# Output products of two mixers moved between the levels of a gated scan, with a new order in banded attention, cut GpSimd passes and one-pass expert weights

**Trace summary.** One profiled execution on the slowest core, in us unless ns is written; L12 is line 12 of the kernel. 1 busy time (PEld: TensorE's weight loads), 2 busy tenths in 40 slices (PEclk: granted clock), 3 DMA queues, 4 the chain that ended last, 5 costly groups with the idle time before them and its releaser, 6 DMA issues. The chain is left out here.

```text
span 4962.2 us, 59761 instructions
## 1 busy us (share of the span) xinstructions
PE 4250.6 (86%) x22943; PEld 2815.8 (57%) x22943; DVE 1981.2 (40%) x3727; ACT 1112.7 (22%) x2167; POOL 801.1 (16%) x811
## 2 busy tenths in 40 slices
PE   6997888968999798988869979997777494999996
PEld 4664555436887565556438867774555443444443
DVE  1224555144554223555254431204766714333332
ACT  1113344131111111334121111102543210011111
POOL 0110000302332111000202210004400101122221
PEclk8999999988999899999979989998998595999998
DMA  6114110368885414110189962104320013999997
GB/s 240 45 47 107 22 40 23 139 247 279 265 267 174 142 59 120 22 40 22 44 343 346 333 233 92 54 31 125 109 83 27 1 38 127 336 331 337 337 331 244
DMA packets 367328, 769.60 MB, mean 155 GB/s; under 512 B 60164, under 2 KB 136620, under 8 KB 365864
## 3 DMA queue, kind: packets, MB, share of 16 engines
q1 hardware_dynamic: 336936, 653.85, 37.9%
q0 software_dynamic: 24432, 90.30, 7.3%
q10 hardware_dynamic: 5712, 22.02, 1.1%
HBM read 650.60 MB, written 115.51 MB: 154 GB/s over the span
## 5 line engine op out<-in xcount | busy, mean ns | idle before, releaser
L3237 PE MATMUL bexp_gu<-bexp_wu,bexp_xT 128*128 128x512 f32 x1024 | 452.7, 595 | 7.6 <-DMA bexp_wu<-in_w_expert_up 4.5
L3237 PEld LDWEIGHTS bexp_gu<-bexp_wu,bexp_xT 128*128 128x128 f32 x1024 | 193.0, 191 | 239.0 <-issue 239.0
L3225 PE MATMUL bexp_acc<-bexp_wd,bexp_hid 128*128 128x512 f32 x512 | 225.1, 592 | 1.0 <-ACT bexp_hid L3179 1.0
L618 PE MATMUL p_ring<-p_hT,p_wc 128*128 128x256 f32 x1008 | 221.3, 382 | 5.1 <-DMA p_wc<-in_w_in 5.1
L618 PEld LDWEIGHTS p_ring<-p_hT,p_wc 128*128 128x128 f32 x1008 | 192.9, 192 | 32.1 <-issue 5.5
L626 PE MATMUL p_ring<-p_wt,p_hT 128*128 128x400 f32 (+2 forms) x480 | 170.8, 516 | 0.0
L2033 PE MATMUL l0exp_gu<-l0exp_xT,l0exp_wg 128*128 128x160 f32 x1024 | 156.0, 306 | 8.9 <-DVE l0exp_xT L2077 4.5
L3264 DVE TENSOR_SCALAR bexp_ex<-bexp_ex 128x512 f32<-128x512 f32 x32 | 15.8, 494 | 368.3 <-ACT bexp_ex L3191 368.3
L1108 PE MATMUL l0mla_scores<-l0mla_kT,l0mla_qT 96*128 96x512 f32 (+1 forms) x312 | 139.9, 536 | 21.2 <-DMA l0mla_qT<-RT 15.0
L3225 PEld LDWEIGHTS bexp_acc<-bexp_wd,bexp_hid 128*128 128x128 f32 x512 | 94.9, 190 | 108.9 <-issue 107.6
L2033 PEld LDWEIGHTS l0exp_gu<-l0exp_xT,l0exp_wg 128*128 128x128 f32 x1024 | 143.3, 192 | 19.0 <-issue 13.6
(11 more groups left out here) (665 smaller groups left out, 8281.5 us busy)
## 6 DMA issues: line engine op xcount, KB each, us to landing
bexp_wu<-in_w_expert_up SPq DMA_DIRECT2D x64, 2048.0 KB, 20.7
bexp_wd<-in_w_expert_down SPq DMA_DIRECT2D x32, 2048.0 KB, 7.9
l0exp_wg<-in_exp_w_gate SPq DMA_DIRECT2D x16, 2048.0 KB, 10.8
l0exp_wu<-in_exp_w_up SPq DMA_DIRECT2D x16, 2048.0 KB, 15.6
l0exp_wd<-in_exp_w_down SPq DMA_DIRECT2D x16, 2048.0 KB, 8.6
l1exp_wg<-in_exp_w_gate SPq DMA_DIRECT2D x16, 2048.0 KB, 9.2
l1exp_wu<-in_exp_w_up SPq DMA_DIRECT2D x16, 2048.0 KB, 14.2
l1exp_wd<-in_exp_w_down SPq DMA_DIRECT2D x16, 2048.0 KB, 10.9
```

Of the source, the lines that this page charges most:

```text
L618: mm = nc.tensor.matmul(out[:, i * PC:(i + 1) * PC], wc[:, k, b * 128:(b + 1) * 128], hT[ch % 2][:, k, :], start=(k == 0), stop=(k == KD - 1))
L3225: mm = nc.tensor.matmul(acc[c][:, :], hid[j][:, f, :], wd[j][:, f, c * 512:(c + 1) * 512], start=(f == 0), stop=(f == KF - 1))
L3237: mm = nc.tensor.matmul(gu[h][:, :], xT[j][:, k, :], wu[j][h][:, k, :], start=(k == 0), stop=(k == KD - 1))
```

**Starting point.**

| | before |
|---|---|
| median of 3 runs | 4965.96 us (4955.68 to 4968.99) |
| profiled execution, its own time | 4964.2 us |
| its span in the trace | 4962.2 us |
| TensorE (PE) busy | 4250.6 us, 86% |
| VectorE (DVE) busy | 1981.2 us, 40% |
| ScalarE (ACT) busy | 1112.7 us, 22% |
| GpSimd (POOL) busy | 801.1 us, 16% |
| granted TensorE clock, mean | 0.931 |

**Task.**

```python
# first block, each layer
b_l = swa_latent(q_l, k_l, v_l, k_c, v_c, sink_gr)         # window of 128 tokens each way, plus context
...
hid = jax.nn.silu(xg @ w_gate) * (xg @ w_up)               # per expert
y = (hid @ w_down) * top_aff[..., None]
xl = xl + g2 * zeros.at[idx].add(y)

# second block
def gla_scan(q, k, v, log_a, s0):                          # forward and backward over the tokens
    b = jnp.cumsum(ac, axis=2)
    a_intra = einsum(q * exp(b_t - b_s), k)                # causal
    o = a_intra @ v + (q * exp(b)) @ s
    s = exp(b_end) * s + (k * exp(b_end - b)).T @ v

ya = diff_attention(...)                                   # 512 wide
yb = gla_mixer(...)                                        # 256 wide: scans, norm, times silu(r)
yn = neighborhood_attention(...)                           # 256 wide
x = x + mod[:, 2] * (concatenate([ya, yb, yn]) @ w_out)
```

**Change tried.** It does six things. (1) In `spread_attention` with three score buffers (windowed and neighbourhood attention) there are three probability buffers, the exponential runs two units ahead instead of one, and the mix of a pair of units is issued in two halves. (2) In `choice_experts` the weight of the expert and the layer's gate are multiplied in one VectorE pass; before, ScalarE did the first and GpSimd the second. (3) GpSimd's passes in `diff_attention` and the bias preparation beside it are cut into pieces, and the first scaling of the queries goes to VectorE. (4) `gated_scans` keeps one set of four PSUM banks; factors are written in place. (5) In the other four banks the products of the differential and the neighbourhood attention with their rows of the output weights are made, in 32 steps of three matmuls between the scores; ScalarE takes each part, GpSimd weighs it with the gate and adds it to the residual `X`. (6) `mix_scans` takes the place of `mix_out`: it multiplies the two blocks of rows that are the scans' own.

```diff
 def spread_attention(...):
+    PARTS = 2 if NBUF > 2 else 1
-        prob = [sb(f"prob{j}", [128, NBLK * 128]) for j in range(2)]
+        prob = [sb(f"prob{j}", [128, NBLK * 128]) for j in range(NBUF)]
...
-                        if i == 0 and u % 2 == 0 and u:
-                            mix(u // 2 - 1)
-                mix(PT - 1)
+                        if i == 0 and u >= 2 and u % 2 < PARTS:
+                            mix(u // 2 - 1, u % 2)
+                for half in range(PARTS):
+                    mix(PT - 1, half)
...
-                exps(0)
+                for u in range(NBUF - 1):
+                    exps(u)
                 for u in range(U):
                     for g in range(len(groups(u))):
                         if by_act(u, g):
                             take(u, g)
-                    if u + 1 < U:
-                        exps(u + 1)
+                    if u + NBUF - 1 < U:
+                        exps(u + NBUF - 1)
...
 def choice_experts(...):
-                    for s in range(NS):
-                        nc.gpsimd.tensor_tensor(y[e % B][s][:, :], y[e % B][s][:, :], gt[s][:, :], ALU.mult).then_inc(gated, 1)
...
-                            nc.scalar.activation(y[j][s][:, at_y:at_y + n_y], acc[g % 3][cap * q:cap * (q + 1), 0:n_y], ACT.Copy,
-                                                 scale=aff[0:cap, e:e + 1]).then_inc(y_ready, 1)
+                            nc.vector.scalar_tensor_tensor(y[j][s][:, at_y:at_y + n_y], acc[g % 3][cap * q:cap * (q + 1), 0:n_y], aff[0:cap, e:e + 1],
+                                                           gt[s][:, at_y:at_y + n_y], ALU.mult, ALU.mult).then_inc(y_ready, 1)
...
 def diff_attention(...):
-                    nc.gpsimd.tensor_scalar(q[h % 2][:, :], q[h % 2][:, :], A_DK ** -0.5, None, ALU.mult).then_inc(q_scaled, 1)
+                    for at in range(0, SEQ, SEQ // 4):
+                        part = q[h % 2][:, at:at + SEQ // 4]
+                        nc.gpsimd.tensor_scalar(part, part, A_DK ** -0.5, None, ALU.mult).then_inc(q_scaled, 1)
...
+                V_.tensor_scalar(q[0][:, :], q[0][:, :], A_DK ** -0.5, None, ALU.mult).then_inc(first_scaled, 1)
...
 def gated_scans(...):
-        bank = [ps(f"bank{j}", [128, G_HEADS, 512]) for j in range(2)]
+        bank = ps("bank", [128, G_HEADS, 512])
+        acc = ps("acc", [128, 3, 512])
+        turnY = ps("turnY", [128, A_HEADS, 128])
...
+                def early(first, last):
+                    for step in range(first, last):
+                        n, s = divmod(step, 2)
+                        t, c = divmod(n, 2)
...
+                        if s == 0 and n >= 3:
+                            pe.wait_ge(part_taken, START + n - 2)
+                        for k in (6, 7, 0) if s == 0 else (1, 2, 3):
...
+                            mm = nc.tensor.matmul(acc[:, n % 3, :], lhs, wt[:, slot_of[k], c * 512:(c + 1) * 512], start=(k == 6), stop=(k == 3))
...
-                score(0)
-                score(1)
-                turn()
-                score(2)
+                early(0, 8)
+                score(0, 0)
+                early(8, 9)
+                score(0, 1)
+                early(9, 10)
+                score(1, 0)
+                early(10, 12)
+                score(1, 1)
+                early(12, 14)
+                turn(0)
+                early(14, 15)
+                turn(1)
+                early(15, 16)
+                score(2, 0)
+                early(16, 18)
+                score(2, 1)
+                early(18, 20)
                 update()
-                for lv in range(3, LV):
-                    score(lv)
+                early(20, 24)
+                score(3, 0)
+                early(24, 26)
+                score(3, 1)
+                early(26, 28)
+                score(4, 0)
+                early(28, 30)
+                score(4, 1)
+                early(30, 32)
+                for lv in range(5, LV):
+                    score(lv, 0)
+                    score(lv, 1)
...
+                def take_part(n):
+                    act.wait_ge(early_done, START + n + 1)
+                    if n >= 2:
+                        act.wait_ge(parted, START + n - 1)
+                    nc.scalar.activation(part[n % 2][:, :], acc[:, n % 3, :], ACT.Copy).then_inc(part_taken, 1)
...
+                def add_part(n):
+                    t, c = divmod(n, 2)
+                    cols = slice(c * 512, (c + 1) * 512)
...
+                    nc.gpsimd.tensor_tensor(part[n % 2][:, :], part[n % 2][:, :], gt[:, cols], ALU.mult).then_inc(weighed, 1)
+                    po.wait_ge(weighed, START + n + 1)
+                    x = X[:, NL + t, cols]
+                    nc.gpsimd.tensor_tensor(x, x, part[n % 2][:, :], ALU.add).then_inc(parted, 1)
...
                 for lv in range(2, LV):
+                    pick(lv, 0)
                     if lv + 1 < LV - 1:
                         differences(lv + 1)
+                    pick(lv, 1)
                     if lv + 1 < LV:
                         factors(lv + 1)
-                    pick(lv)
...
+def mix_scans(nc, name, GO, wt, gt, X, identity, energy):
...
+                def project(n):
+                    pe.wait_ge(taken, START + n + 1)
+                    if n >= 3:
+                        pe.wait_ge(gated_s, START + n - 2)
+                    for c in range(2):
+                        for k in range(KG):
+                            mm = nc.tensor.matmul(acc[n % 3][:, c * 512:(c + 1) * 512], mT[n % 2][:, k, :], wt[:, k, c * 512:(c + 1) * 512],
+                                                  start=(k == 0), stop=(k == KG - 1))
+                    mm.then_inc(projected, 1)
...
+                for n in range(T):
+                    ve.wait_ge(projected, START + n + 1)
+                    if n >= 2:
+                        ve.wait_ge(squares, START + n - 1)
+                    nc.vector.tensor_tensor(gated[n % 2][:, :], acc[n % 3][:, :], gt[:, :], ALU.mult).then_inc(gated_s, 1)
+                    ve.wait_ge(gated_s, START + n + 1)
+                    xt = X[:, CTX_TILES + n, :]
+                    nc.vector.tensor_tensor(xt, xt, gated[n % 2][:, :], ALU.add).then_inc(added, 1)
...
```

More of the change, by code:

```diff
@@ L2531, in gated_scans @@
         one = sb("one", [128, 1])
-        ql, kl = [sb(f"ql{j}", [128, SEQ]) for j in range(2)], [sb(f"kl{j}", [128, SEQ]) for j in range(2)]
         E = [sb(f"E{j}", [128, 2, SEQ]) for j in range(2)]
+        low = t1[0:G_RANK, :, :]
         mk = sb("mk", [128, LV, CH], i32)
@@ L2586, in _ @@
+                turn_mixed(0)
                 pe.wait_ge(gates_in, START + 96)
-                for d in range(2):
-                    for n, (s, m) in enumerate(spans):
-                        mm = nc.tensor.matmul(bank[d][:, n, 0:m], wd[:, d, :], low[:, d, s:s + m], start=True, stop=True)
+                for d, out in enumerate((flat, flat_acc)):
+                    for s, m in spans:
+                        mm = nc.tensor.matmul(out[:, s:s + m], wd[:, d, :], low[:, d, s:s + m], start=True, stop=True)
@@ L2616, in turn, with score @@
-                def turn():
-                    pe.wait_ge(states_ready, START + 4)
-                    for d in range(2):
-                        pe.wait_ge(picked, START + d + 1)
-                        for s in range(UP):
-                            c = order[d][s]
-                            tp = nc.tensor.transpose(flat[d][:, s * 128:(s + 1) * 128], kb[:, d, c * CH:(c + 1) * CH], identity[:, :])
-                        tp.then_inc(turned, 1)
+                def score(lv, half):
+                    if half == 0:
+                        pe.wait_ge(level_ready, START + 2 * (lv + 1))
+                    if lv == 0:
+                        pe.wait_ge(gate, START + 1) if half == 0 else pe.wait_ge(copied, START + 1)
+                    elif lv == 1:
+                        pe.wait_ge(copied, START + 2) if half == 0 else pe.wait_ge(picked, START + 1)
+                    elif lv == 2:
+                        pe.wait_ge(turn_taken, START + 2) if half == 0 else pe.wait_ge(picked, START + 3)
+                    elif lv == 3 and half == 0:
+                        pe.wait_ge(state, START + 2 + 2 * UP)
+                    else:
+                        pe.wait_ge(picked, START + 2 * (lv - 1) + half)
+                    for i in range(HALF):
+                        cols = slice((half * HALF + i) * CH, (half * HALF + i + 1) * CH)
+                        for h in range(G_HEADS):
+                            rows = slice(h * G_DK, (h + 1) * G_DK)
+                            mm = nc.tensor.matmul(bank[:, h, i * CH:(i + 1) * CH], E[lv % 2][rows, 1, cols], E[lv % 2][rows, 0, cols], start=True, stop=True)
+                    mm.then_inc(scored, 1)
@@ new lines, in turn @@
+                def turn(d):
+                    pe.wait_ge(states_ready, START + 4)
+                    if d == 0:
```

(116 more changed lines are left out.)

335 lines of the change are left out of this document (201 added, 134 removed).

**Effect.** The kernel now needs 2.5% less time.

The changed kernel takes 4838.42 us (median of 4 runs, 4833.83 to 4843.11) where the kernel before takes 4965.36 us in the same session: a ratio of 0.9747, with a 95% interval of 0.9730 to 0.9764, some 127 us less. The forecast was 4887 us, 4845 to 4935.

A forecast was written before the change was run, and what follows sets the result against it. VectorE was taken to limit the scans, where TensorE waits, and TensorE the output product. Gains of 38 (scans and product, net), 25, 3, 5 and 8 us sum to 79 us less: 4887 us, 4845 to 4935 in eight of ten cases.

The forecast's parts named there:

- The output product: Product stage behind the scans: 192 of 256 records move between the levels, stage falls from 130 to about 40 us.
- The scans: Gated scans grow: about 10 us before level 2, 25 over levels 2 to 4, 5 to the end, 12 for GpSimd's additions.
- The strongest way to a slower kernel: Scans: TensorE's clock stays low, early products take 170 us in line with the scores, about 4990 us; slower 0.07.
- The windowed attentions: Both layers: exponentials two units ahead and the halved mix win back somewhat over half of TensorE's idle time, 25 us.
- The differential attention: Differential attention: it starts sooner and is held less by long GpSimd passes, 8 us less.
- The experts: Expert stages: the loops are TensorE's already, their tails lose a GpSimd pass, 5 us less.
- The neighbourhood attention: Neighbourhood attention: exponentials two units ahead and the halved mix win back perhaps 3 us.

**Why the forecast had the direction and missed the size.**

The main cause of the 127 us is three gains in waiting and order: the scans and the output product together -40.7 us, since products went into the scans where TensorE had waited (the product -90.6 us, the scans +49.9 us), the two windowed attentions -41.3 us, and the differential attention -26.7 us. The expert stages add -14.5 us. The forecast had -38, -25, -8 and -5. So the part that carries most of the diff was foreseen to within 3 us. What failed is the size of the three other terms: they were 16.3, 18.7 and 9.5 us too small, which is nearly all of the 48 us by which the forecast fell short, past the fast end of its range.

**The output product.** The forecast: 192 of 256 records move into the scans, the stage falls by 90 us. It fell from 132.8 to 42.2 us, 90.6 less, at the rate that was read (0.44 us a record).

**The scans.** The forecast: 52 us more. Of these, 40 came from alternation on one set of banks and from products in line with the scores (10 before level 2, 25 over levels 2 to 4, 5 to the end), and 12 from GpSimd's additions beside VectorE. The scans grew by 49.9 us. With the products left out they took 175.1 us where they had taken 151.2 us, so one set of banks alone costs 23.9 us and the products 26.0 us. The additions do slow VectorE: its records took 114.1 us, and 98.7 us with the products left out. How much of these 15.4 us lengthens the stage was not measured. That the sum came so close is partly luck. From the first scores of level 5 to the end, where the products have run out, the scans grew by 10.2 us where 5 were forecast, and before that by 18.7 and 21.0 us, 39.7 us where 10 + 25 + 12 = 47 were.

The strongest way to a slower kernel, the products at the low clock, some 170 us long, didn't come: their 192 records took 90.7 us. The granted clock of the scans, a mean over its two levels (1.2 and 2.4 GHz, 0.5 and 1 of full speed), rose from 0.56 to 0.79. TensorE, which waited between the levels before, now works between them: a group of 32 score records takes 1.17 us between products, at a granted clock of 1.00, and 2.09 us once they have run out, at 0.50.

**The windowed attentions.** The forecast: somewhat over half of TensorE's idle time comes back, 25 us. 41.3 us came back, 16 more. Two things were off in this term. The idle time was read in stretches of 150 and 125 us inside the stages, 35 us in all; over the whole stages it was 27 + 19 = 46 us. And not somewhat over half of it went but 38 us, for there were two waits, and the two edits took one each. In the first layer TensorE's scores waited 9.9 us for ScalarE's exponential and its transposes 5.9 us for ScalarE's copy; both waits were gone after. Turned back alone, each edit cost its part: with the exponential one unit ahead again the attentions took 35.7 us longer, with the mix undivided again 8.8 us. These add up to 44.5 us, a little over the 41.3 us, so they partly fill the same gaps.

**The differential attention.** The forecast: it starts sooner and is held less by long GpSimd passes, 8 us. It won 26.7 us. The mechanism was named, and its size was not read. The row that has it is the mean of VectorE's combine of the two probability maps, 2169 ns beside single records of 1.55 us: 69.4 - 32 x 1.55 = 19.8 us in which VectorE stood in an instruction and waited for GpSimd. In the changed kernel the 32 records took 52.1 us, 17.3 less. The rest hangs on the gate's reciprocals, which stood between a combine and the next maxima: put back there alone, with the combines still at 52.1 us, they cost the stage 7.9 us. 17.3 + 7.9 = 25.2 us, nearly all of the 26.7. The earlier start gave little: from the second block's first work to the stage's first output tile it took 472.2 us before and 471.0 after.

With GpSimd's passes whole again, alone, the stage lost only 6.0 us, and the combines waited 10.6 us where they had waited 19.8 us in the kernel before. Both undone is the stage of before, since it has no other change but the first scaling, which lies ahead of its first tile. There 26.7 us are lost, where 6.0 + 7.9 = 13.9, so 12.8 us hang on the two together, and 9.2 of them (19.8 - 10.6) stand in the combines. The traces show how they can: a whole pass of 6.95 us cost 3.2 us where a combine fell into it and nothing where it began right behind one, and the reciprocals move the units against the passes. In the order of before the four bias additions made the combines 12.7 us longer and the gate's addition 2.8 us; with the reciprocals ahead the same passes made them 6.2 us longer and not at all. The other 3.6 us of the 12.8 were not traced.

The Trainium skill, page "SBUF — State Buffer", section "Who interferes with whom", says that VectorE and GpSimd share a pair of ports under an exclusive lock, that an instruction of VectorE with two inputs in SBUF contends with a GpSimd instruction that reads SBUF and not with one that only writes it, and that issue order decides which of the two is blocked. The trace of the kernel before agrees: a combine, which reads two maps in SBUF, was issued 0.11 us into a bias addition of 6.92 us and took 8.16 us; another, issued 0.27 us into GpSimd's clearing of a tile (8.17 us, it only writes), took 1.55 us.

**The experts.** The forecast: a GpSimd pass less in each tail, 5 us. The stages won 14.5 us. With the stages of before put back the two tails took 10.7 us more and the first loop 4.1 us more. The tail lost more than one pass of 2.3 us: the first layer's two sets stood behind one another (4.63 us), and the first set waited for the second to be weighed. The second layer's tail is less certain: it fell by 2.5 us with the change and grew by 4.3 us with the old stages put back.

**The neighbourhood attention.** The forecast: 3 us less; it was 1.4. TensorE was busy 86.7 of 90 us there already (3710 to 3800 us). The halved mix gives it 4.0 us (with the mix undivided it took 138.4 us), and the exponential two units ahead takes 1.8 us back.

**What to carry to other kernels.**

Look at the mean of one instruction form beside its shortest record before you count an engine as busy: a mean of 2169 ns for an instruction that needs 1550 was waiting here, and it had the price of GpSimd's passes in it. Where VectorE combines two tiles in SBUF, cut GpSimd's passes beside it into pieces shorter than the work between two such instructions, and put side work where VectorE waits anyway, not between an instruction and the one that releases the next unit. Read idle time over the whole stage, and name the wait that each edit removes; if each wait has its edit, forecast that nearly all of it goes.

**What the runs showed of the hardware.**

A whole GpSimd pass of 7 us cost anything from nothing to 6.6 us, by where it fell: with equal passes the differential attention took 252.6 us with the gate's reciprocals behind VectorE's combines and 231.9 us with them ahead. Pieces are not free on GpSimd's side: the bias additions are 27.8 us in four whole passes and 38.0 us in forty pieces, in the same order of VectorE's work. Short passes slow VectorE too: beside GpSimd's additions of the products (1.3 us at their shortest) the multiplication of the keys in the scans took 1.95 us on the mean, and 1.24 us without them. The matmul clock followed the work put between the scores: the first four records of the early products took 3.78 us at a granted clock of 0.50, the next such four 1.88 us at 1.00. And TensorE's busy time can hold waits: with the exponential one unit ahead it read 151.29 of 167 us in the first windowed attention, more than the 138.81 us of the changed kernel for as good as the same records (1072 and 1074). The clock explains a part at most (0.96 and 0.99): at 1.00 a group of four score records took 1.18 us in the one and 0.82 us in the other.
